# Two transformer blocks on one core: the first inputs of a layer made in halves, the last pieces computed tile by tile

**Profiler page.** One profiled execution on the slowest core, in us unless ns is written; L12 is line 12 of the kernel. 1 busy time (PEld: TensorE's weight loads), 2 busy tenths in 40 slices (PEclk: granted clock), 3 DMA queues, 4 the chain that ended last, 5 costly groups with the idle time before them and its releaser, 6 DMA issues.

```text
span 2619.2 us, 38379 instructions
## 1 busy us (share of the span) xinstructions
PE 2551.1 (97%) x15966; PEld 2299.3 (88%) x15966; DVE 1631.5 (62%) x2045; ACT 1268.1 (48%) x1639; POOL 22.2 (1%) x28
## 2 busy tenths in 40 slices
PE   7899999999999998999999999999999989999998
PEld 7788787899998888999899999999988889999886
DVE  4676675667757776666555664555565566666655
ACT  5656765545556644444444443444445434444543
POOL 0000000000000000000000000000000000000000
PEclk9899999999999999999999999999999999999999
DMA  6444444577757784877577666767765547776654
GB/s 200 145 137 130 137 129 161 176 250 248 237 192 248 260 274 134 266 260 244 165 227 251 213 216 206 227 182 237 238 190 183 186 145 236 220 218 220 207 191 139
DMA packets 250462, 532.03 MB, mean 203 GB/s; under 512 B 16440, under 2 KB 18816, under 8 KB 250160
## 3 DMA queue, kind: packets, MB, share of 16 engines
q1 hardware_dynamic: 249232, 526.58, 63.7%
q0 software_dynamic: 896, 2.94, 0.3%
q10 hardware_dynamic: 160, 0.05, 0.0%
HBM read 527.41 MB, written 2.10 MB: 202 GB/s over the span
## 4 chain that ended last, share of the span: by engine, by line
PE 89%; DVE 4%; ACT 4%; issue 2%; DMA 0%; SPq 0%; DVEq 0%; ACTq 0%
PE proj L853 14%; PE proj L855 14%; PE proj L854 14%; PE proj L861 12%; PE proj L862 12%; PE proj L863 12%; PE att L901 2%; PE att L884 2%; ACT w_hi L1143 1%; DVE w_lo L1505 1%; PE att L1028 1%; PE att L947 1%; PE att L1019 1%; PE att L876 1%; PE att L1056 0%
## 5 line engine op out<-in xcount | busy, mean ns | idle before, releaser
L1505 DVE TENSOR_TENSOR w_lo<-raw,w_hi 128x1024 fp32r<-128x1024 f32 x808 | 982.7, 1218 | 751.7 <-ACT w_hi L1143 749.6
L1143 ACT ACTIVATE w_hi<-raw 128x1024 fp32r<-128x1024 f32 x808 | 845.5, 1052 | 781.9 <-PE proj L855 392.5
L861 PE MATMUL proj<-h_hi,w_hi 128*128 128x256 f32 x2816 | 815.5, 290 | 19.4 <-DVE h_lo L1606 9.5
L863 PE MATMUL proj<-h_hi,w_lo 128*128 128x256 f32 x2816 | 802.2, 285 | 0.0
L862 PE MATMUL proj<-h_lo,w_hi 128*128 128x256 f32 x2816 | 802.1, 285 | 0.0
L853 PE MATMUL proj<-w_hi,h_hi 128*128 128x512 f32 (+1 forms) x1812 | 726.2, 401 | 4.7 <-DVE w_lo L1505 4.5
L855 PE MATMUL proj<-w_hi,h_lo 128*128 128x512 f32 (+1 forms) x1812 | 706.2, 390 | 0.0
L854 PE MATMUL proj<-w_lo,h_hi 128*128 128x512 f32 (+1 forms) x1812 | 705.1, 389 | 0.0
L861 PEld LDWEIGHTS proj<-h_hi,w_hi 128*128 128x128 f32 x2816 | 545.8, 194 | 26.1 <-issue 14.2
L862 PEld LDWEIGHTS proj<-h_lo,w_hi 128*128 128x128 f32 x2816 | 545.8, 194 | 1.2
L863 PEld LDWEIGHTS proj<-h_hi,w_lo 128*128 128x128 f32 x2816 | 545.3, 194 | 0.0
(11 more groups left out here) (230 smaller groups left out, 1313.9 us busy)
## 6 DMA issues: line engine op xcount, KB each, us to landing
raw<-in_a_w_in SPq DMA_DIRECT2D x320, 512.0 KB, 4.5
raw<-in_mod_w SPq DMA_DIRECT2D x192, 512.0 KB, 4.0
raw<-in_w_in_odd SPq DMA_DIRECT2D x128, 512.0 KB, 4.3
raw<-in_b_w_in SPq DMA_DIRECT2D x128, 512.0 KB, 3.8
raw<-in_w_in_even SPq DMA_DIRECT2D x96, 512.0 KB, 3.7
raw<-in_w_out_even SPq DMA_DIRECT2D x32, 512.0 KB, 4.1
raw<-in_w_out_odd SPq DMA_DIRECT2D x32, 512.0 KB, 5.8
raw<-in_a_w_out SPq DMA_DIRECT2D x32, 512.0 KB, 4.6
```

The lines of the kernel that those rows point to most:

```text
L861: pe.matmul(o, hi[:, kk, ws], x_hi[:, xk], start=start and b % 2 == 0, stop=False)
L863: done = pe.matmul(o, lo[:, kk, ws], x_hi[:, xk], start=False, stop=stop and b % 2 == 1)
L1143: act.activation(m.w_hi[u.n % SPLIT_N][:, 0:size], m.raw[i][:, 0:size], ACT.Copy).then_inc(s.hi_ready, 1)
L1505: dve.tensor_tensor(m.w_lo[ring][:, 0:size], m.raw[i][:, 0:size], m.w_hi[ring][:, 0:size].bitcast(F32), ALU.subtract).then_inc(s.lo_dve, 1)
```

**Old kernel.**

| | before |
|---|---|
| time, median of 3 runs | 2615.67 us (2612.85 to 2619.43) |
| the profiled execution's own time | 2620.97 us |
| its span | 2619.2 us |
| TensorE busy | 2551.1 us (97%) |
| VectorE busy | 1631.5 us (62%) |
| ScalarE busy | 1268.1 us (48%) |
| chain that ended last, TensorE's share | 89% |
| mean granted TensorE clock | 0.988 |

**Reference program.**

```python
# layers 0 and 1
h = rmsnorm(x, ln)
q, k, v, ..., z = split(h @ w_in)
x = x + (mix(q, k, v) * silu(z)) @ w_out
# layers 2 and 3
mod = silu(c) @ mod_w[i] + mod_b[i]
shift, scale, gate = split(mod)
h = rms_norm(x, norm_w[i]) * (1.0 + scale) + shift
y = mixer(h, w_in[i]) @ w_out[i]
x = x + gate * y
# at the end
return rms_norm(x, final_norm_w)
```

**Patch.** It has seven parts.

- The first input pair of layers 0, 2 and 3 is made k-tile by k-tile: the two k-tiles go through two PSUM banks, and each has its own signals, so the first unit can start on its first k-tile.
- In slot order, the first splits and the first inputs of layer 0 alternate, and the split that lay in the boundary slot of a layer comes behind that slot's inputs.
- The scaling of x by the row norm in layers 2 and 3 (`xn`), all VectorE's before, goes to ScalarE for all pairs from the third on; pair 0 is shared, one tile each, and pair 1 stays on VectorE.
- The last two units of a layer (after layers 1, 2 and 3) run tile by tile; the last residual add is cut into halves for tile 1, whose squares ScalarE and VectorE share.
- The 16 narrow products that sum up the modulation are cut in two where they lie at a boundary; 8 come one slot earlier.
- In layers 1, 2 and 3 the value projection comes before the query and key projections of its group.
- x is fetched a piece after every two weight units, not after every one; and the final output is stored in another order, one of four stores by ScalarE's queue.

```diff
@@ halves
-        slot = boundary if p < HEAD_PAIRS else first + p - HEAD_PAIRS
+        slot = boundary + 0.1 + 0.2 * p if p < HEAD_PAIRS else first + p - HEAD_PAIRS
...
+        if p == 0 and layer != 1:
+            it.fine = max(layer, 1)
+            it.banks = (m % 4, (m + 2) % 4)
+            plan.units[first].fine = it.fine
@@ modulation
+        if cols_at:
+            plan.at(cols_at - 1, "mod_pre", third=j, banks=(3,))
@@ make_plan (the same in layers 2 and 3)
-        for c in qkv[-1]:
-            plan.run(c)
+        for k in (2, 0, 1):
+            plan.run(qkv[-1][k])
...
-        plan.at(max(u.n - AHEAD, -1), "split", unit=u)
+        slot = u.n - AHEAD
+        if slot < 0:
+            slot = -1 + 0.2 * u.n
+        elif slot in ends[1:]:
+            slot += 0.5
+        plan.at(slot, "split", unit=u)
@@ TensorE
+def tensor_tail(pe, w, m, s, plan, c):
+
+    for tile in range(TILES):
+        o = m.proj[c.n % 2][:, tile * CHUNK:(tile + 1) * CHUNK]
+        for u in plan.units[c.last - 1:c.last + 1]:
+            w.wait_ge(s.lo_dve, u.n + 1)
+            w.wait_ge(s.h_done, plan.h_index[c.phase, u.pair] + 1)
...
+                pe.matmul(o, x_hi, w_hi, start=False, stop=False)
+                pe.matmul(o, x_hi, w_lo, start=False, stop=False)
+                done = pe.matmul(o, x_lo, w_hi, start=False, stop=u.last and kk == UNIT_K - 1)
+        if tile == 0:
+            done.then_inc(s.tail_done, 1)
+    done.then_inc(s.unit_done, 2)
...
+    if u.fine:
+        w.wait_ge(s.h_first, u.fine)
+    else:
+        w.wait_ge(s.h_done, plan.h_index[c.phase, u.pair] + 1)
...
     for kk in range(UNIT_K):
+        if u.fine and kk == 1:
+            w.wait_ge(s.h_done, plan.h_index[c.phase, u.pair] + 1)
@@ ScalarE
+        elif kind == "xn" and it.pair != 1:
+            w.wait_ge(s.rstd_new, it.layer - 1)
+            cols = slice(it.pair * UNIT_K * P, (it.pair + 1) * UNIT_K * P)
+            for tile in range(TILES):
+                if it.pair >= HEAD_PAIRS or tile == 1:
+                    done = act.activation(m.mixed[:, tile, cols], m.x_res[:, tile, cols], ACT.Copy, scale=m.rstd(tile))
+            done.then_inc(s.xn_act, 1)
@@ VectorE
-                            last.then_inc(s.x_done, 1)
+                            a, b = slice(0, CHUNK // 2), slice(CHUNK // 2, CHUNK)
+                            dve.tensor_tensor(xs[:, 1, a], xs[:, 1, a], part[:, a], ALU.add).then_inc(s.x_tail, 1)
+                            dve.tensor_tensor(xs[:, 1, b], xs[:, 1, b], part[:, b], ALU.add).then_inc(s.x_done, 1)
...
-        elif kind == "xn":
-            w.wait_ge(s.dve_step, rstd_at)
+        elif kind == "xn" and it.pair < HEAD_PAIRS:
+            w.wait_ge(s.rstd_new, it.layer - 1)
@@ SyncE
-        if 0 < j < D // CHUNK:
-            sp.dma_start(m.x_res[:, :, columns(j)], x[:, :, columns(j)]).then_inc(s.x_landed[j], 16)
+        if j % 2 == 0 and 0 < j // 2 < D // CHUNK:
+            sp.dma_start(m.x_res[:, :, columns(j // 2)], x[:, :, columns(j // 2)]).then_inc(s.x_landed[j // 2], 16)
```

More of the change, by code:

```diff
@@ L172 @@
     last: bool
+    fine: int = 0
 @dataclass
@@ L195 @@
     ready: int = 0
+    fine: int = 0
+    dve_n: int = 0
+    act_n: int = 0
 @dataclass
@@ L201 @@
     count: int
-ORDER = ["rows", "squares", "split", "mod_start", "mod", "unit", "evac", "resid", "sum", "row", "gate", "mod_cols",
+ORDER = ["rows", "squares", "split", "mod_start", "mod", "unit", "evac", "resid", "sum", "row", "gate", "mod_pre", "mod_cols",
          "xn", "hin", "pv", "av", "ho", "ho_copy", "ho_sum", "ho_norm", "ho_scale", "ex", "zp", "wm", "tr", "rc", "hout", "mod_gate", "hg_mm", "hg_cross", "keysT", "queryT", "kT_copy", "qT_copy",
@@ L341, in halves @@
         it = plan.at(slot, "hin", layer=layer, pair=p, n=m, banks=(m % 4,), h_free=free)
+        if p == 0 and layer != 1:
+            it.fine = max(layer, 1)
+            it.banks = (m % 4, (m + 2) % 4)
+            plan.units[first].fine = it.fine
         if layer >= 2:
-            plan.at(boundary if p <= HEAD_PAIRS else slot - 1, "xn", item=it)
+            plan.at(boundary if p < HEAD_PAIRS else boundary + 0.2 if p == HEAD_PAIRS else slot - 1, "xn", item=it)
         h["index"][2 * layer, p] = m
@@ L370, in modulation @@
     if third < 2:
-        plan.at(max(slot + 1, cols_at), "mod_cols", third=j, layer=layer, banks=(3,))
+        if cols_at:
+            plan.at(cols_at - 1, "mod_pre", third=j, banks=(3,))
+        plan.at(max(slot + 1, cols_at), "mod_cols", third=j, layer=layer, banks=() if cols_at else (3,), part=KT // 2 if cols_at else 0)
     else:
@@ L430, in make_plan @@
     outs = out_projection(plan, 1, t["w_out_odd"][0], range(PAIRS))
-    done = [stick_items(plan, g, qkv[g][2].last + 2, 5) for g in range(4)]
+    done = [stick_items(plan, g, qkv[g][1].last + 2, 5) for g in range(4)]
     plan.slot_of.update({(1, g, key): c.slot for g in range(4) for key, c in zip("qkv", qkv[g])})
@@ L442, in make_plan @@
         qkv.append([])
-        for k in range(9):
+        for k in (2, 0, 1, 3, 4, 5, 6, 7, 8):
             form = "token" if k % 3 == 2 else "feature"
@@ L470, in make_plan @@
                     plan.chunk(3, 6, w, 2 * D + c0, "token", "slot", slot=a + 2, after_pv=free)])
-        for key, c in zip("qkv", qkv[-1]):
-            plan.slot_of[3, g, key, 0] = c.slot
-            plan.run(c)
+        for key, k in zip("vqk", (2, 0, 1)):
+            plan.slot_of[3, g, key, 0] = qkv[-1][k].slot
+            plan.run(qkv[-1][k])
     for g in range(4):
@@ L478, in make_plan @@
     outs = out_projection(plan, 3, t["b_w_out_2"][0], range(PAIRS))
-    plan.ready.update({(3, g): qkv[g][-1] for g in range(4)})
-    done = [soft_items(plan, 3, g, qkv[g][-1].last + 2, 2) for g in range(4)]
+    plan.ready.update({(3, g): qkv[g][1] for g in range(4)})
+    done = [soft_items(plan, 3, g, qkv[g][1].last + 2, 2) for g in range(4)]
     gated = gates(plan, zs, done)
@@ L561, in number @@
         elif kind == "xn":
-            it.part = n
+            it.dve_n = count["xn_dve"] = count.get("xn_dve", 0) + (it.pair < HEAD_PAIRS)
+            it.act_n = count["xn_act"] = count.get("xn_act", 0) + (it.pair != 1)
         elif kind == "hin":
             if it.layer >= 2:
[L565 to L569, removed]
+                it.ready = count["val"] = count.get("val", 0) + 1
+            use(it, kind, it.banks, s.h_done, it.n + 1)
         elif kind == "hout":
@@ L599, in number @@
             use(it, kind, it.banks, s.ho_sq, n)
+        elif kind == "mod_pre":
+            use(it, kind, it.banks, s.mod_vec_ready, count.get("mod_cols", 0) + 1)
         elif kind == "mod_cols":
@@ L743, in __init__ @@
         self.row_ready = sem("row_ready")
-        self.xn_ready = sem("xn_ready")
+        self.xn_dve = sem("xn_dve")
+        self.xn_act = sem("xn_act")
+        self.h_mm_first = sem("h_mm_first")
+        self.h_hi_first = sem("h_hi_first")
+        self.h_first = sem("h_first")
+        self.val_first = sem("val_first")
+        self.val_ready = sem("val_ready")
+        self.sums_clear = sem("sums_clear")
         self.tail_done = sem("tail_done")
@@ L820, in __init__ @@
         self.pool_step = sem("pool_step")
+def tensor_tail(pe, w, m, s, plan, c):
[4 more added lines that the diff above has]
+            w.wait_ge(s.h_done, plan.h_index[c.phase, u.pair] + 1)
+            place = plan.h_index[c.phase, u.pair] % H_RING
+            for kk in range(UNIT_K):
+                xs = slice(kk * SEQ + tile * P, kk * SEQ + (tile + 1) * P)
+                x_hi, x_lo = m.h_hi[:, place, xs], m.h_lo[:, place, xs]
+                ws = slice(kk * CHUNK, (kk + 1) * CHUNK)
+                w_hi, w_lo = m.w_hi[u.n % SPLIT_N][:, ws], m.w_lo[u.n % SPLIT_N][:, ws]
+                pe.matmul(o, x_hi, w_hi, start=False, stop=False)
[4 more added lines that the diff above has]
+    done.then_inc(s.unit_done, 2)
 def tensor_unit(pe, w, m, s, plan, u):
     c = u.chunk
+    if c.tail and u.n >= c.last - 1:
+        if u.last:
+            tensor_tail(pe, w, m, s, plan, c)
+        return
     w.wait_ge(s.lo_dve, u.n + 1)
-    w.wait_ge(s.h_done, plan.h_index[c.phase, u.pair] + 1)
+    if u.fine:
+        w.wait_ge(s.h_first, u.fine)
+    else:
+        w.wait_ge(s.h_done, plan.h_index[c.phase, u.pair] + 1)
     if u.first and c.psum_sem is not None:
@@ L1010, in tensor_program @@
                     at = j * SEQ + tile * P
-                    done = pe.transpose(m.bank(it.banks[0], at, at + P), src[:, tile, k * P:(k + 1) * P], m.ident)
+                    done = pe.transpose(m.bank(it.banks[j if it.fine else 0], at, at + P), src[:, tile, k * P:(k + 1) * P], m.ident)
+                if it.fine and j == 0:
+                    done.then_inc(s.h_mm_first, 1)
             done.then_inc(s.h_mm, 1)
@@ L1052, in tensor_program @@
             done.then_inc(s.query_mm, 1)
-        elif kind == "mod_cols":
+        elif kind in ("mod_pre", "mod_cols"):
```

(104 more changed lines are left out.)

32 lines of the change are left out of this document (18 added, 14 removed).

**Forecast.** The prediction took TensorE to bound the kernel almost everywhere, except the start, two boundaries and the end. Savings of 5 + 9 + 1.4 = 15.4 us gave 2600 us, range 2592 to 2609.

**Outcome.** The edit hardly moved the run time (-0.49%).

The changed kernel takes 2604.96 us (median of 4 runs, 2602.32 to 2607.79) against 2617.55 us before (4 runs, 2612.85 to 2620.70). The ratio is 0.9951, with a 95% interval of 0.9937 to 0.9966: 12.6 us faster, about half a per cent.

A forecast was written before the change was run, and what follows sets the result against it.

The forecast's parts named there:

- three savings: Start of layer 0, the two boundaries before layers 2 and 3, and the end: 5 + 9 + 1.4 = 15.4 us.
- The start: Layer 0's first product starts near 10.5 us instead of 16.96, with 5 us kept.
- The gap at a boundary: Before layers 2 and 3: last product to next product falls from 9.6 to about 7.3 us, 2.2 us saved.
- The refill: First units of layers 2 and 3: 3.8 us each instead of 4.30 without VectorE's scaling, 2.6 us over five units.
- the forecast's own two terms: At each boundary before layers 2 and 3: 2.2 us in the gap and 2.6 in the refill, booked as 4.5.
- The end: End of the kernel: halved adds and squares and a second store queue give 1.4 us.
- Values first: Value projection before query and key in layers 1, 2 and 3: gives nothing by itself.
- The way to the other side: Early units: ScalarE's scaling and late x pieces delay some 25 weight splits by 1.05 us each, giving 2630 us; slower: 0.03.

**Why the prediction held, and where its steps missed.**

The forecast was 2600 us, as a sum of three savings of 15.4 us together; measured were 2604.96 us, 12.6 less than the 2617.55 us before. The main cause of the gain is that inputs come sooner, in two places of about equal worth. At the start, the first product no longer stands behind the third weight piece: with the start alone changed, the kernel before became 6.3 us faster. At the two boundaries and the end, with the start put back, the rest brought 5.5 us. That hangs on the refill, the first units of a layer, whose inputs are made while TensorE waits: with the scaling of x for the third and later pairs returned to VectorE, the changed kernel lost 6.5 us, of which 6.0 are seen in the trace at the two boundaries.

**The start, forecast at 5 us.** The mechanism was right: the first product was forecast near 10.5 us and came at 10.48, instead of 16.96. The term was sized too small; alone it measured 6.3 us, as nothing behind it took the lead back.

**The gap at a boundary, forecast to shrink from 9.6 to about 7.3 us.** It shrank from 9.56 to 6.12 and 6.99 us, more than forecast. But the step booked the whole difference as saved, although it had just said that half of the narrow products only change place. Those that come earlier take 1.84 us, ahead of the last product. Of 3.4 and 2.6 us less in the gap, 1.6 and 0.7 are true savings there, not 2.2. This step failed.

It also took the rows of the first boundary for both. At the second one the kernel before waited for the norm chain, which ended at 2110.55 us, and not for the narrow products, which had ended at 2109.52; so moving half of them took nothing off that wait and only lengthened layer 2. Whether the kernel is faster with them left in place there was not tried. And the 2.07 us of scaling, of which half was to fall away, were mostly not work: GpSimd's clear of the modulation sum ran beside it. At the second boundary the scaling stood at 1.16 us, and three such scalings took 0.88 us together at the first boundary when the clears were left out. The 2.57 us less at the second boundary are 0.57 up to the start of the scaling, 0.64 in the scaling and 1.36 behind it, where half a pair is made and not a whole one; with the first pair whole again the first products came 1.4 us later.

**The refill, forecast at 3.8 us a unit instead of 4.30.** It is 3.78, and 4.30 again with the scaling back on VectorE; that move alone brings the eighth unit, the first that needs the last input pair, 2.9 and 3.1 us forward, where 2.6 was forecast. What the sum left out is that the split moved behind the boundary's inputs makes the first round hold two splits, 2.36 us instead of 1.23. The halves of the first pair gain more than the gap alone shows: with that pair whole again the eighth unit came 1.8 and 1.9 us later, as the refill starts behind the first unit, and that unit was slower too, 5.4 us at a granted clock of 0.56 instead of 4.6 at 0.67. From last product to eighth unit the trace has 5.8 and 5.6 us less, or 4.0 and 3.8 without what was only moved, against 4.5 forecast (the forecast's own two terms, 2.2 and 2.6, add up to 4.8). The errors partly cancelled.

**The end, forecast at 1.4 us.** From the last gate product to the end it is 11.55 us instead of 12.57, a saving of 1.0. Of this 0.2 lies ahead of the finished row norm, in the halved adds and squares, and 0.8 behind it, in scaling and storing the output.

**Values first, forecast as nothing.** This step failed too: it costs. With values last again, the rest of layer 3 took 461.36 us instead of 462.72. A unit in the token form of the values (12 products of 512 columns) is 0.16 us cheaper for TensorE than one in the feature form of queries and keys (24 of 256). Values first puts seven token units where the refill takes 3.78 us whatever the form, so the feature units lie where TensorE bounds. By the same comparison the order costs about 1.0 us in layer 2, where 1.5 to 1.8 us of the 2.6 seen are a stretch at low clock, and 0.4 in layer 1. The time of that run, 2604.40 us against 2604.96, is too close to show it.

**The sum.** 6.3 for the start, 4.0 and 3.8 for the boundaries, 1.0 for the end, less 0.4, 1.0 and 1.4 in layers 1, 2 and 3, is 12.3 us; measured were 12.6. The parts come from different runs, so an agreement this close is partly luck.

**What the pair of traces shows beyond that.** The two profiled executions are 18.8 us apart, and three stretches hold the surplus. From the first product to the row-norm product of layer 0 they differ by 2.3 us (27.45 and 25.12), but three other kernels with the new start took 27.2 to 27.5. The rest of layer 0 differs by 2.5 us (472.18 and 469.72), but the same code took 471.2 us in three other kernels and 472.1 in a fourth. Layer 1 took 485.75 us in the changed kernel's trace and 487.3 in four other kernels with the same layer 1, so this trace is 1.5 us short there. Together these are 6.3 us, and 18.8 less 12.6 is 6.2. None of the three is a gain of the change.

The way to the other side, ScalarE's added work and late x pieces holding up the early units, did not show: with the start alone changed, layer 0 from its first product to the row-norm product of layer 1 took 496.5 us, against 499.6 before. Its price, 25 units at 1.05 us on top of the forecast, would have given about 2626 us and not 2630. Two small things stay open: how much of the start's gain belongs to the order, the halves and the x fetch (they were only tried together), and what makes the remaining 0.3 us in layer 3.

**What to carry to other kernels.**

A pipeline that is bound by TensorE on average can be bound by a loop through two other engines while it fills; read the round length from the chain of waits, and take out of that loop what another engine can do. Work moved from behind a barrier to ahead of it is not saved: subtract it before booking a shorter gap, and where a wait covered it behind the barrier, as at the second boundary here, leave it there. A duration on the chain can hold a hold-up by another engine: look at what ran beside it before halving it. Where a stretch is bound by another engine, put the forms there that are dear for TensorE, not the cheap ones. Before a difference between two traces is booked as a gain, look at the same stretch in other kernels that share its code.

**What the runs showed of the hardware.**

A GpSimd clear held up some VectorE operations and not others. A tensor-scalar operation of 128x2 that took 0.17 us without the clear took 1.28 beside it, and it ended 0.03 us after the clear did. At the first boundary an elementwise product of two tensors (at 993.19 us) ran in 0.16 us while the clear (992.81 to 994.61) was on. The Trainium skill, page "SBUF — State Buffer", section "SBUF: two separate sides", says that the port pair shared by GpSimd and VectorE is an exclusive lock for one instruction at a time, taken by VectorE's two-port operations, and by those with two SBUF inputs only against a GpSimd operation that reads. By that rule, the trace agrees: the clear only writes, and it held the tensor-scalar operation but not the product of two tensors.

The same 6144 columns of a unit take 2.88 us as 24 products of 256 columns and 2.72 us as 12 of 512: the starts are 0.120 and 0.227 us apart. At the low level of the granted clock, 1.2 GHz, the first unit's products of 256 columns start 0.21 us apart. The Trainium skill, page "TensorE: Matmul & The Clock Gate", section "Back-to-back issue gap", gives columns over 1.2 at the low level, an estimate of 213 ns here, and the trace agrees; at the high level, for products by themselves, it gives columns over 2.4 plus 2.5 ns, an estimate of 109 ns for 256, and the trace has 120. The same section says that in a stream of weight loads and products both set the spacing.

Executions of one program differ by whole stretches at low clock. Between 20 and 50 us the changed kernel's trace has a granted clock of 1.00, and that with values last 0.94:

```profile
20.00:50.00 30.00, 27.52 (x229) 27.33 (x230) 18.30 (x37) 21.05 (x33) 0.00 (x0) 1.00 0.66 225
```

```profile
20.00:50.00 30.00, 26.31 (x208) 26.10 (x208) 16.27 (x35) 20.96 (x34) 0.00 (x0) 0.94 0.61 213
```

A share of 0.06 of 30 us is 1.8 us, and TensorE is at the row-norm product of layer 0 25.12 us after its first product in the one and 27.51 in the other, though both run the same code there. Layer 2 behind its eighth unit shows the step by itself: 1066.15 us with a granted clock of 1.00 from 1580 to 1610 us and values last, 1065.90 before and 1068.77 after with 0.94 there, and 1070.30 in the kernel with the first pair whole, with 0.89 from 1585 to 1615; behind the eighth unit the last two run the same code. In the timed runs of the kernel before, those of 2612.4 to 2613.5 us have a mean granted clock of 0.991 and those over 2620 us 0.988 to 0.990. That such stretches make all of the spread between runs was not shown.
